# Expert blocks: raw x1 rows instead of a normalised copy, and 5 MB of expert 1's weights loaded ahead

**Profile.** The page is one execution under the profiler, slowest core; times in us unless marked ns, Lnnn a source line. Parts: engine busy times, 40 slices in busy tenths (PEclk is TensorE's granted clock), DMA queues, the critical chain, the costliest instruction groups (busy, mean ns, idle before and its releaser), DMA issues.

```text
span 1384.3 us, 20630 instructions
## 1 busy us (share of the span) xinstructions
PE 1306.0 (94%) x8039; PEld 748.6 (54%) x8039; DVE 503.4 (36%) x1125; ACT 151.6 (11%) x305; POOL 124.6 (9%) x225
## 2 busy tenths in 40 slices
PE   6999999989999999999999989999999999999996
PEld 4777787767776554444444444444444444444442
DVE  2223799995025322222222222322222322222222
ACT  1012343003116000000000000000000000000000
POOL 0000009940000000000000000000000000000000
PEclk9999999999999999999999999999999999999998
DMA  9953142173334999999999999999999999999993
GB/s 347 316 194 111 43 160 84 60 268 122 122 125 187 370 426 426 425 424 425 424 426 427 425 425 425 424 425 426 426 425 424 425 425 425 426 426 416 426 425 121
DMA packets 68222, 458.70 MB, mean 331 GB/s; under 512 B 11835, under 2 KB 14357, under 8 KB 35534
## 3 DMA queue, kind: packets, MB, share of 16 engines
q1 hardware_dynamic: 55765, 440.54, 77.0%
q10 hardware_dynamic: 8105, 13.08, 2.8%
q0 software_dynamic: 4320, 4.65, 1.0%
HBM read 464.03 MB, written 8.18 MB: 341 GB/s over the span
## 4 chain that ended last, share of the span: by engine, by line
PE 52%; DMA 46%; issue 1%; DVE 1%; ACT 0%; SPq 0%; ACTq 0%; DVEq 0%
DMA wbuf<-in_w 45%; PE bank L704 13%; PE bank L1005 13%; PE bank L836 9%; PE bank L973 4%; PE bank L1032 3%; PE bank L677 3%; PE bank L650 3%; DMA x_sb<-in_x_prompt 1%; PE bank L922 1%; PE bank L978 0%; PE bank L944 0%; PE bank L719 0%; PE bank L759 0%; PE bank L893 0%
## 5 line engine op out<-in xcount | busy, mean ns | idle before, releaser
L1005 PE MATMUL bank<-wbuf,reg 128*64 128x256 f32 x3968 | 464.3, 384 | 45.6 <-DMA wbuf<-in_w 43.8
L1005 PEld LDWEIGHTS bank<-wbuf,reg 128*64 128x64 f32 x3968 | 273.8, 137 | 283.2 <-issue 96.3
L1091 DVE TENSOR_TENSOR x_sb<-x_sb,bank 128x512 f32<-128x512 f32 (+1 forms) x260 | 166.7, 684 | 265.6 <-PE bank L973 261.5
L1032 PE MATMUL bank<-wbuf,reg 128*64 128x512 f32 x992 | 223.6, 598 | 0.5 <-ACT reg L622 0.5
L704 PE MATMUL bank<-reg,wbuf 128*128 128x288 f32 x768 | 190.1, 406 | 0.0
L704 PEld LDWEIGHTS bank<-reg,wbuf 128*128 128x128 f32 x768 | 144.4, 190 | 38.2
L1032 PEld LDWEIGHTS bank<-wbuf,reg 128*64 128x64 f32 x992 | 66.4, 136 | 155.8 <-issue 135.6
L973 PE MATMUL bank<-reg 64*128 64x512 f32 x496 | 139.8, 642 | 1.1 <-DVE reg L1447 1.1
L836 PE MATMUL bank<-reg,wbuf 128*128 128x288 f32 x512 | 126.8, 409 | 3.8 <-issue 3.8
L1192 DVE SCALAR_TENSOR_TENSOR reg<-reg,small 128x256 f32<-128x256 f32 x348 | 122.8, 429 | 0.0
L836 PEld LDWEIGHTS bank<-reg,wbuf 128*128 128x128 f32 x512 | 97.9, 192 | 31.1 <-issue 4.1
(11 more groups left out here) (204 smaller groups left out, 537.1 us busy)
## 6 DMA issues: line engine op xcount, KB each, us to landing
wbuf<-in_w SPq DMA_DIRECT2D x186, 2048.0 KB, 24.6
wbuf<-in_w_in SPq DMA_DIRECT2D x28, 1024.0 KB, 11.8
wbuf<-in_w_out SPq DMA_DIRECT2D x16, 1024.0 KB, 10.1
x_sb<-in_x_prompt ACTq DMA_DIRECT2D x4, 1024.0 KB, 6.1
h_rows<-reg ACTq DMA_DIRECT2D x2, 1024.0 KB, 4.7
out<-x_sb SPq DMA_DIRECT2D x4, 512.0 KB, 4.2
reg<-in_cache_k ACTq DMA_DIRECT2D x1, 1024.0 KB, 14.4
x_sb<-in_cache_v ACTq DMA_DIRECT2D x1, 1024.0 KB, 12.0
```

Of the source, the lines that this page charges most:

```text
L1005: ins = pe.matmul(bank[b][BLK * half_:BLK * half_ + BLK, 0:256], xw[:, 2 * (k % 8) + k // 8, :], w[:, k, 256 * half_:256 * half_ + 256], s ...
L1032: ins = pe.matmul(bank[2 + part_][BLK * half_:BLK * half_ + BLK, :], hT[:, c % 2, c // 2, :], w[:, c, 1024 * half_ + 512 * part_:1024 * ha ...
L1091: return dve.tensor_tensor(out, a, b, ALU.add)
```

**Starting point.**

- median of three runs: 1388.48 us (1385.91 to 1388.50)
- profiled execution, its own time: 1386.47 us
- span of the profile: 1384.3 us
- TensorE busy: 1306.0 us, 94% of the span
- weight loads of TensorE (PEld): 748.6 us
- VectorE, ScalarE, GpSimd busy: 503.4, 151.6, 124.6 us
- HBM read: 464.03 MB
- w1 and w3 products (L1005): 464.3 us busy, 45.6 us idle before them, 43.8 of it until a load landed
- chain that ended last: TensorE 52%, DMA 46%

**Reference program.**

```python
x = x + jnp.concatenate([c, o], axis=-1) @ w_out              # x1
h2 = rms_norm(x, norm2_g).reshape(B * T, D_MODEL)
y = x + hier_moe(h2, ...)
...
# hier_moe: top-1 of 4 groups, top-2 of the group's 8 experts; blocks of rows per expert
def run_block(args):
    rows, e = args
    xb = x_pad[rows]
    hdn = jax.nn.silu(xb @ w1[e]) * (xb @ w3[e])              # 2048 x 512 each
    return hdn @ w2[e]                                        # 512 x 2048
```

**Patch.** Nothing is normalised ahead of the blocks any more. The raw rows `x3` are stored as `x1_rows` and gathered; the factor of each row's slot is carried through the slot product (`rstd_of`) and applied in the SiLU of the w1 product and in the gating of the w3 product. The first block is taken from `x3` by matmuls whose output is already turned, and the gathered rows are turned by matmuls on 64 x 64 tiles. The place of `h2` in SBUF takes all of expert 1's w1 and a quarter of its w3, loaded before the table is known; step 1 is therefore always expert 1. The first blocks of all experts are numbered first, then the further blocks of experts with more than 64 rows.

```diff
+            sp.wait_ge(yt_ps, 4)
+            sp.wait_ge(outs, OUTS_MIX)
+            for i, (b, c, size) in enumerate(((0, 0, 2), (0, 2, 2), (1, 0, 1))):
+                sp.dma_start(next_w[i], weights(b, 1, c, size)).then_inc(next_in[i], 16)
             sp.wait_ge(steps_ready, 1)
             n = step_count(sp)
-            with sp.Fori(1, NSTEP) as s:
+            with sp.If(2 < n):
+                e = sp.value_load(steps_i[0:1, 2:3], min_val=0, max_val=NE - 1)
+                sp.wait_ge(w_free[0][1], 1)
+                sp.dma_start(view(wbuf[0], 0, 2 * CK * GC), weights(0, e, 0, 2)).then_inc(w_in_sem[0][0], 16)
+                sp.wait_ge(h1_ps, 1)
+                sp.dma_start(view(wbuf[0], 2 * CK * GC, 2 * CK * GC), weights(0, e, 2, 2)).then_inc(w_in_sem[0][2], 16)
+            freed(1, 1)(1)
+            sp.dma_start(view(wbuf[1], CK * GC, CK * GC), weights(1, 1, 1, 1)).then_inc(w_in_sem[1][0], 16)
+            freed(1, 1)(3)
+            sp.dma_start(view(wbuf[1], 2 * CK * GC, 2 * CK * GC), weights(1, 1, 2, 2)).then_inc(w_in_sem[1][2], 16)
+            expert(2, 1, freed(2, 1))
+            with sp.If(2 < n):
+                e = sp.value_load(steps_i[0:1, 2:3], min_val=0, max_val=NE - 1)
+                for b in (1, 2):
+                    expert(b, e, freed(b, 2))
+            with sp.Fori(3, NSTEP) as s:
...
+            for i, (t0, nt) in enumerate(TILES):
+                act.dma_start(x1_rows[t0:t0 + nt, :], x3[0:nt, i, :]).then_inc(x1_stored, 16)
...
-            for i, (t0, nt) in enumerate(TILES):
-                act.activation(h2[0:nt, i, :].rearrange("t (k p) -> t k p", k=KT),
-                               x3[0:nt, i, :].rearrange("t (p k) -> t k p", k=KT), ACT.Copy,
-                               scale=misc[0:nt, 13 + i:14 + i]).then_inc(h2_ready, 1)
-                act.wait_ge(h2_ready, i + 1)
-                act.dma_start(h2_rows[t0:t0 + nt, :], h2[0:nt, i, :]).then_inc(h2_stored, 16)
...
-                act.activation(h1s, bk(0, 256), ACT.Silu).then_inc(h1_sb, 1)
+                act.activation(h1s, bk(0, 256), ACT.Silu, scale=rstd_of[:, bass.ds(s, 1)]).then_inc(h1_sb, 1)
...
-            for i in range(8):
-                pe.matmul(bk(7, 512), ones, row[:, 0:512], start=True, stop=True)
+            for q in range(4):
+                pe.matmul(bank[7][32 * q:32 * q + 32, :], ident[0:TS, 0:TS], x3[0:TS, 2, 512 * q:512 * q + 512],
+                          start=True, stop=True, skip_group_check=True)
+            for i in range(5):
+                pe.matmul(bk(6, 512), ones, row[:, 0:512], start=True, stop=True)
...
+            def dispatch():
+
+                pe.wait_ge(window_ready, 3)
+                for k in range(KT):
                     for i, (t0, nt) in enumerate(TILES):
-                        for half_ in range(2):
-                            at = 1024 * half_ + 512 * part_
-                            ins = pe.matmul(bank[4 + part_][BLK * half_:BLK * half_ + BLK, :], window[0:nt, i, :],
-                                            h2[0:nt, i, at:at + 512], start=(i == 0), stop=(i == 2))
-                    ins.then_inc(xd_ps, 1)
+                        ins = pe.matmul(bk(4 + k // 8, BLK, at=BLK * (k % 8)),
+                                        x3[0:nt, i, :].rearrange("t (p k) -> t k p", k=KT)[:, k, :], window[0:nt, i, :],
+                                        start=(i == 0), stop=(i == 2))
+                    if k % 8 == 7:
+                        ins.then_inc(xw_ps, 1)
 
             def turn_tokens(s):
...
-                    for j in range(4):
-                        c = 4 * part_ + j
-                        ins = turn(bk(4 + part_, P, at=P * j), xd[:, P * c:P * c + P])
-                    ins.then_inc(xw_ps, 1)
+                pe.matmul(bank[4][0:BLK, 0:1], ones[:, 0:BLK], row[:, 0:1], start=True, stop=True)
+                for k in range(KT):
+                    for h in range(2):
+                        own = slice(BLK * h, BLK * h + BLK)
+                        ins = pe.matmul(bank[4 + k // 8][own, BLK * (k % 8):BLK * (k % 8) + BLK],
+                                        xd[own, :].rearrange("t (p k) -> t k p", k=KT)[:, k, :], ident[own, own],
+                                        start=True, stop=True)
+                    if k % 8 == 7:
+                        ins.then_inc(xw_ps, 1)
...
-                        ins = pe.matmul(bk(2, 3 * NSTEP, at=128), ohr[0:nt, 2 * i + c, :], ohs[0:nt, 2 * i + c, :],
+                        ins = pe.matmul(bk(2, 4 * NSTEP, at=128), ohr[0:nt, 2 * i + c, :], ohs[0:nt, 2 * i + c, :],
...
-                        if isinstance(s, int) and s == 0 and (b, c) == (0, NCH - 1):
+                        if isinstance(s, int) and s == 0 and (b, c) == (1, 0):
                             slots()
...
-            link(dve.tensor_scalar(nblk[:, 0:1], nblk[:, 0:1], 1.0, None, ALU.max))
-            link(dve.tensor_tensor_scan(cum, ones[:, 0:NE], nblk, 0.0, ALU.mult, ALU.add))
+            link(dve.tensor_scalar(nblk[:, 0, 0:STATIC], nblk[:, 0, 0:STATIC], 1.0, None, ALU.max))
+            link(dve.tensor_tensor_scan(cum.rearrange("p a e -> p (a e)"), ones[:, 0:2 * NE],
+                                        nblk.rearrange("p a e -> p (a e)"), 0.0, ALU.mult, ALU.add))
...
-            def gated():
-                mul(hg, h1s, bk(1, 256)).then_inc(hg_ready, 1)
+            def gated(s):
+                dve.scalar_tensor_tensor(hg, bk(1, 256), rstd_of[:, bass.ds(s, 1)], h1s, ALU.mult, ALU.mult
+                                         ).then_inc(hg_ready, 1)
```

More of the change, by code:

```diff
@@ L43 @@
 NONE = 8192
+STATIC = 2
 RC = 64
@@ L177, in hybrid_layer @@
         assert 6 * T <= 1024 + 3 * T
[L179 to L182, removed]
+        next_w = [reg[:, CK * GC * at:CK * GC * (at + size)] for at, size in ((0, 2), (2, 2), (4, 1))]
+        o = 5 * CK * GC
+        x1T = view(reg, o, KT, T)
         xd = reg[:, o:o + 1024]
@@ L191, in hybrid_layer @@
         h1s, hg, hT = reg[:, o:o + 256], reg[:, o + 256:o + 512], view(reg, o + 512, 2, 2, BLK)
-        o += 768
-        window = view(reg, o, 3, BLK)
-        o += 3 * BLK
+        assert o + 768 <= 5 * CK * GC + KT * T
+        o = 5 * CK * GC + KT * T
+        lT = view(reg, o, T)
+        window = view(reg, o + T, 3, BLK)
+        o += T + 3 * BLK
+        sq_junk = view(reg, o, 512)
         ohr = view(reg, o, 6, P)
[L196 to L199, removed]
+        ohs = view(reg, o + 6 * P, 6, 4 * NSTEP)
+        o += 6 * (P + 4 * NSTEP)
+        assert o <= 2 * KT * T + (NH + NKV) * T + CJ * (PAST + TP) + CJ * NB * (PAST + TB) + 4 * T
         rt0 = o = 2 * KT * T + (NH + NKV) * T + CJ * (PAST + TP) + CJ * NB * (PAST + TB) + 4 * T
@@ L213, in hybrid_layer @@
         hot1, hot2, hot = part(3, NE), part(3, NE), part(3, NE)
-        cnt, nblk, cum, sid = (part(NE) for _ in range(4))
-        rnk, blk, stp = (part(3, 2) for _ in range(3))
-        tle, tab, rank0 = part(NE), part(1), part(3)
+        cnt = part(NE)
+        nblk, cum, sid = (part(2, NE) for _ in range(3))
+        rnk, blk, stp, later = (part(3, 2) for _ in range(4))
+        tle, tab, rank0, past = part(2, NE), part(1), part(3), part(1)
         gsum, gates, tokid = part(3), part(3, 2), part(3)
         rbc = part(NG + NE)
-        junk = part(12, NE)
-        gate_of, tok_of, idx_f, half = part(NSTEP), part(NSTEP), part(NSTEP), part(1)
+        junk = part(18, NE)
+        gate_of, tok_of, rstd_of, idx_f, half = part(NSTEP), part(NSTEP), part(NSTEP + 1), part(NSTEP), part(1)
         idx_all = part(NSTEP).bitcast(U32)
         eps = misc[:, 0:1]
-        sq_junk = view(reg, CJ * T, 512)
         diag = prob[:, 0, 0:3 * P].rearrange("p (i t) -> p i t", i=3)
         rms = rr[:, 0, :]
-        h2_rows = nc.dram_tensor("h2_rows", (T, D), F32, kind="Internal").ap()
+        x1_rows = nc.dram_tensor("x1_rows", (T, D), F32, kind="Internal").ap()
         bank = [ctx.enter_context(nc.psum_tensor(f"bank{b}", [P, 512], F32)) for b in range(8)]
@@ L254, in hybrid_layer @@
             sem(n) for n in ("yh_ps", "yh_sb", "y_ps", "yT_a", "yT_v", "yt_ps", "x1_part", "wr_zero", "lT_ps", "lT_sb"))
-        h2_ms, h2_sum, h2_rt, h2_rec, h2_ready = (sem(n) for n in ("h2_ms", "h2_sum", "h2_rt", "h2_rec", "h2_ready"))
+        h2_ms, h2_sum, h2_rt, h2_rec = (sem(n) for n in ("h2_ms", "h2_sum", "h2_rt", "h2_rec"))
         x1T_ps, x1T_v, x1T_a, wr_gain = sem("x1T_ps"), sem("x1T_v"), sem("x1T_a"), sem("wr_gain")
@@ L261, in hybrid_layer @@
         ohs_ready, rows_ps, rows_ready = sem("ohs_ready"), sem("rows_ps"), sem("rows_ready")
-        h2_stored, gathered, chosen_ready = sem("h2_stored"), sem("gathered"), sem("chosen_ready")
+        x1_stored, gathered, chosen_ready = sem("x1_stored"), sem("gathered"), sem("chosen_ready")
+        next_in = [sem(f"next_in{i}") for i in range(3)]
         sum_ps, sum_sb, last_ps, last_sb, y_out = (sem(n) for n in ("sum_ps", "sum_sb", "last_ps", "last_sb", "y_out"))
```

(140 more changed lines are left out.)

**Predicted.** The prediction took the weight stream to bound all 31 steps. Early load -2.2, later first product +1.5, turn +1.3 and slot product +0.4 made about +1 us: 1389.5 us, no change, range 1384 to 1403.

**Effect.** Slower: a run takes 3.9% more time than it did.

The changed kernel takes 1441.31 us (median of four, 1440.74 to 1441.73) against 1388.22 us of the kernel before (1385.91 to 1388.50, four runs): a ratio of 1.0386, 95% interval 1.0368 to 1.0404. It is 53 us slower, above the forecast range.

The account below looks back on a forecast made before the run.

Parts of the forecast that it names:

- the steps are bound by the weight stream: All 31 expert steps: a late step lasts 30.17 us with 28.27 us of TensorE work and the DMA engines full.
- the new turn, 64 small instructions: Turn of gathered rows: each step gains 1 to 1.8 us of TensorE work, hidden late on; counted once, +1.3 us.
- steps might become TensorE-bound: Strongest way to slower: small turns cost 2 us more per step, 62 against 45.6 us of waits; 1402 us; slower 0.4.
- The first dispatch: Before the first product: 96 instructions for 24, some 11 us against 5.81, begun about 2 us sooner; product 1 to 2 us later.
- Step 0: Work ahead of the awaited w3 buffer: one turn's extra, +1.3 us in the sum, and the wide slot product, +0.4 us.
- What the early 5.24 MB win: Weight stream: 12.6 us seem won, but it waits for the third expert's w3 buffer, so at most 2.2 us.
- Faster by a cheap dispatch, 1384 us,: Whole kernel: a faster result needs a cheap first dispatch and would take 1384 us; chance of faster 0.2.

**Why the prediction was wrong.**

The main cause of the 53 us is TensorE work that the change added in place of cheap work. With the turns of gathered rows as eight wide instructions again, the kernel took 1405.6 us instead of 1441.3; with the first dispatch in its old form as well, 1391.2 us. So the turns cost 36 us and the dispatch 14 us, taken away in this order; the dispatch alone was not put back. In both kernels the columns of the gathered rows come in another order than the reference's, so they measure a cost and are no kernels to use. The 3 to 4 us that are left over the kernel before are not separated by a run; the old dispatch reads elements of x3 that lie 16 apart and takes 10.9 us instead of 5.8, and the first product after it begins at half clock.

- **That the steps are bound by the weight stream** was right for the kernel before (28.3 us of work in 30.2 us) and did not survive the change. The prediction put the new turn, 64 small instructions, at 2 to 2.9 us, a gain of 1 to 1.8 us a step that stays hidden behind the stream. It took 3.76 us, 2.7 us more than the eight turns. This is the step that failed most: 30 x 2.7 = 80 us were added, only the 45 us that TensorE used to wait could hide some of them, which leaves 35, and a late step became 30.78 us of TensorE without a gap. The estimate rested on a neighbouring row of 64-wide weights (45 ns an instruction) and on tiles of a quarter of the array running side by side; they took 58 ns each.
- **That steps might become TensorE-bound** was named as the strongest way to slower, with 2 us more per step and 1402 us. The mechanism was the right one; its size was too small (2.7 us per step were measured), and the late start was not in it.
- **The first dispatch** was put at 11 us and was to begin 2 us sooner, so that the first product would start 1 to 2 us later. It took 26.85 us and the product started 21 us later. It also began 1.3 us later, at 441.56 us instead of 440.23: in two stretches ahead of it, 420 to 422 and 434 to 436 us, the granted clock was 0.50, where the trace of the kernel before has 1.00. The count of instructions was right; the price was taken from rows at the full clock, and from 2 us after its beginning the granted clock was 0.50, one of the two levels (1.2 GHz), until 474 us. Halving the 24.9 us at that level gives an estimate of 14 us for the dispatch at the full clock, so even then it would have been more than the 5.8 us it replaced. Four times the columns (49.3 us, half clock), the old order of the work before it, or plain numbers in place of the one-hot window (26.83 us each) did not keep the clock; the old form of the dispatch did, for all its 10.9 us.
- **Step 0** was to grow by a turn and 0.4 us. It grew by 7.2 us, from 26.5 to 33.7: the turn's 2.6 us, a first product that still began at half clock, and a wait of 1.8 us instead of 0.8 for the gather of step 1. That gather was issued 17 us after the start of the first product instead of 13, as the slot product now runs behind 80 instructions of it instead of 64, the first 5 us of them at half clock.
- **What the early 5.24 MB win** was put at 2.2 us at most, not the 12.6 us that the bytes would take, since a stream that is ahead must wait for the w3 buffer that step 1 reads. The mechanism held, and the size within the noise: with turns and dispatch in their old forms the kernel took 1391.2 us with the early load (1389.7 to 1394.6) and 1393.6 us without it (1392.7 to 1395.2), and with it the DMA engines stood at 7 GB/s between 492 and 496 us, where without it they moved 436 GB/s. They stood for about 7 us; the prediction had 11.
- **Faster by a cheap dispatch, 1384 us,** had a chance of 0.2. No run had such a dispatch, so this stays untested: even the old form took 10.9 us on x3, against 5.8 us on the normalised copy. With both pieces of TensorE work in their old forms and the early load kept, the ratio to the kernel before was 1.0032 (1.0018 to 1.0045).

**What to carry to other kernels.**

Bytes loaded ahead are only kept if the buffers behind them also come free earlier; follow the stream to the first buffer that the compute engine still holds, and count no more than the distance to it. In a kernel with 28.3 us of compute under a 30.2 us stream, an addition of over 1.9 us per step, in whatever disguise, turns the bound round, so a new form of matmul in the loop is worth measuring by itself first. Take a dispatch's price at both clock levels: a stretch of unusual instructions may not keep the level of the rows from which its price was taken.

**What the runs showed of the hardware that was not expected.**

- 64 instructions on 64 x 64 tiles, alternating between two opposite quarters of the array and writing one bank, took 3.71 us, 58 ns each. Of products on the whole array, 16 instructions of 512 columns took 7.06 us in the kernel before, 0.44 us each, so 64 columns would take 55 ns: the two tiles won nothing over one after the other. The Trainium skill (TensorEngine Tiling (Array Packing), Key Properties) says that different tiles can execute LdWeights and Matmul in parallel; the trace of these pairs, which write one bank, shows no gain from it. Halves of the array did gain in the same kernel: per column and instruction the w1 and w3 product, which alternates between two column halves, took 0.43 ns (64 instructions of 256 columns in 7.05 us), and the adding up of the sums, which alternates between two row halves that write two banks, 0.52 ns (4 of 512 columns in 1.06 us), against 0.86 ns on the whole array and 0.91 ns in the quarters. The runs do not tell whether the weight loads (PEld 3.62 us of 3.80 in the stretch of the small turns), the few columns or the shared bank is the reason.
- TensorE's granted clock fell from 1.00 to 0.50 inside the changed kernel's first dispatch, in which TensorE was busy for 24.90 of 24.90 us, and stayed there for 30 us; it came back some 5 us into the dense w1 product. The table of the Trainium skill (TensorE: Matmul & The Clock Gate, Part 1) has two states, 4/8 and 8/8; the trace agrees, with 0.50 and 1.00 in all stretches shown that hold no change of level. The table calls the half level the idle or cold one; TensorE was not idle here by the trace. Ahead of the dispatch the same work ran at 0.50 in the changed kernel and at 1.00 with only the turns put back (434 to 436 us, TensorE busy for all of both): the level that the same work gets can differ from one profiled execution to another.
- 24 instructions with the same weights and 512 moving columns each took 5.81 us with moving elements side by side and 10.87 us with elements 16 apart, both at full clock.
